# Hybrid conv/mLSTM layer: the second front's x tiles in six buffers, its norms and the down weights' gates spread over the down blocks, the last output tile in halves

### What does this kernel compute?

```python
def reference(x, c, ...):
    mod = silu(c) @ w_ada + b_ada
    sh1, sc1, gt1, sh2, sc2, gt2 = split(mod, 6)
    h = rmsnorm(x, g_norm_mix) * (1.0 + sc1) + sh1
    x = x + gt1 * mixer(h, ...)            # gated conv + chunkwise mLSTM, merged, w_out
    h = rmsnorm(x, g_norm_ffn) * (1.0 + sc2) + sh2
    a, gt = split(h @ w_up)                # each 2816 wide
    x = x + gt2 * ((silu(causal_dwconv(a, conv_ffn_w)) * gt) @ w_down)
    return rmsnorm(x, g_final)
```

### Which lines change?

Six x buffers hold the tiles of stage 1's front: the two from before, two in the second half of region E (the buffers of t3 until then) and two in region F (the buffers of the convolution until then). Six loads are issued before the first down block, the last two as buffers 0 and 1 are read. A norm is no longer split over two jobs: norms 0 and 1 are issued after block 0, norm 2 after block 2, norms 3 and 4 after block 4, norm 5 after block 5, norms 6 and 7 after block 7; the transpositions after blocks 3, 6 and 9. The gates of the second half's weights are issued after blocks 2, 4 and 5 and behind the job, no longer after blocks 2, 3 and 4 and ahead of it. The last tile of stage 1 has the sum of squares of its left half taken after i=0, that of its right half after i=1, and its scaling and store are split into two halves.

```diff
         xs_t = at("F", 0, [128, NTP])
         u_t = at("F", 4160, [128, NTP + 2])
         t3_t = at("F", 8336, [128, NTP])
+        xdn = [at("E", 8320 + i * 4160, [128, D]) for i in range(2)] + [at("F", 12480 + i * 4168, [128, D]) for i in range(2)]
         sgf_t = [at("F", 0, [128, NTP]), at("F", 8336, [128, NTP])]
         Sm = [at("F", 12512 + i * 1024, [128, 4, 128], BF16) for i in range(2)]
         Xs = [at("F", 14560, [128, 4, 257])]
@@ -1241,6 +1242,14 @@
                 S.op("dve", lambda e: e.tensor_tensor(out=wv, in0=wv,
                                                       in1=gt2bc[:, i * 512:(i + 1) * 512].rearrange("p (o n) -> p o n", o=1).to_broadcast([128, kn, 512]),
                                                       op=ALU.mult), reads=[r_wslot[s_], r_gt2], writes=[r_wslot[s_]])
+
+            out_done = []
+
+            def sumsq_half(xv, r_x, half):
+                sq, r_s = stat_col()
+                S.op("act", lambda e: e.activation(out=sqj[:, half * 512:half * 512 + 512], in_=xv[:, half * 512:half * 512 + 512], func=AF.Square, accum_out=sq),
+                     reads=[r_x], writes=[r_sqj, r_s])
+                return sq, r_s
 
             head, tail = tbs[:1], tbs[1:]
             gsl = {}
@@ -1280,7 +1289,7 @@
 
 
             main = [c for c in range(nch) if chunks[c][1] == 128]
-            jobs = hooks.get("during_down", lambda *_: [])([r for gg in r_h2 for r in gg])
+            jobs = hooks.get("during_down", lambda *_: [])([r for gg in r_h2 for r in gg], r_tf + r_as)
             for i in range(2):
                 for c in main:
                     t0 = chunks[c][0]
@@ -1293,20 +1302,38 @@
                     xv = x1v(c)
                     S.op("dve", lambda e: e.tensor_tensor(out=xv[:, i * 512:(i + 1) * 512], in0=psum[:, b, :], in1=xv[:, i * 512:(i + 1) * 512], op=ALU.add),
                          reads=[r_bank[b], r_x1[c]], writes=[r_x1[c]])
+                    last = not first and c == main[-1]
+                    if last and i == 0:
+                        half_sq = sumsq_half(xv, r_x1[c], 0)
+                        base, r_base = stat_col()
+                        S.op("act", lambda e: e.activation(out=base, in_=half_sq[0], func=AF.Identity, scale=1.0 / D, bias=EPS),
+                             reads=[half_sq[1]], writes=[r_base])
                     if i == 1:
-                        rs, r_rs = rms_rstd(xv, [r_x1[c]])
-                        S.op("dve", lambda e: e.scalar_tensor_tensor(out=xv, in0=xv, scalar=rs, in1=gfinbc[:], op0=ALU.mult, op1=ALU.mult),
-                             reads=[r_x1[c], r_rs, r_gfin], writes=[r_x1[c]])
                         orow = chunks[c][2] - 2048
-                        S.dma("sp", y_d[orow:orow + 128, :], xv, reads=[r_x1[c]], writes=[r_y])
-                    elif c in main[2:5]:
-                        dn_tile(1)
+                        if last:
+                            sq1, r_sq1 = sumsq_half(xv, r_x1[c], 1)
+                            sd, r_sd = stat_col()
+                            S.op("act", lambda e: e.activation(out=sd, in_=sq1, func=AF.Sqrt, scale=1.0 / D, bias=base), reads=[r_sq1, r_base], writes=[r_sd])
+                            rs, r_rs = recip(sd, r_sd)
+                            pieces = [(0, 512), (512, D)]
+                        else:
+                            rs, r_rs = rms_rstd(xv, [r_x1[c]])
+                            pieces = [(0, D)]
+                        for a0, a1 in pieces:
+                            r_p = Res("out")
+                            S.op("dve", lambda e: e.scalar_tensor_tensor(out=xv[:, a0:a1], in0=xv[:, a0:a1], scalar=rs, in1=gfinbc[:, a0:a1], op0=ALU.mult, op1=ALU.mult),
+                                 reads=[r_x1[c], r_rs, r_gfin], writes=[r_p])
+                            S.dma("sp", y_d[orow:orow + 128, a0:a1], xv[:, a0:a1], reads=[r_p], writes=[r_y])
+                            out_done.append(r_p)
                     if jobs:
                         jobs.pop(0)()
+                    if i == 0 and c in (main[2], main[4], main[5]):
+                        dn_tile(1)
                 free_w(*si_dn[i])
             for jb in jobs:
                 jb()
-            hooks["out"] = {"B": r_act[0:8], "C": r_act[8:16], "F": r_act[16:22] + r_as, "D": r_x1 + r_tf, "E": r_x1 + r_tf}
+            S.reuse(r_x1, out_done)
+            hooks["out"] = {"B": r_act[0:8], "C": r_act[8:16], "F": r_act[16:22] + r_as + r_xdn, "D": r_x1 + r_tf + r_xdn, "E": r_x1 + r_tf + r_xdn}
 
         sml = [sb(f"sml{i}", [128, 12]) for i in range(2)]
 
@@ -1329,37 +1356,38 @@
         r_pre = r_xnp + r_kwp + [r_bk]
         hooks0 = {"B": r_kwp, "C": r_xt[2:6], "D": r_xnp, "E": r_xnp + [r_bk] + r_xfr, "F": [r for i in range(2) for r in r_hTp[i]]}
         r_h1 = new_h("h1_", LAY[1][2])
-
-        def during_down(olds):
+        r_xdn = RL("xdn", 4)
+
+        def during_down(olds, lines):
+
             for g in range(3):
                 S.reuse(r_h1[g], olds)
+            S.reuse(r_xdn, lines)
             chunks, _, groups = LAY[1]
-            seq, late, held = [], [], []
-            asked = [load_x(chunks[0][2], chunks[0][1])]
-
-            def end():
-                while held:
-                    next(held.pop(0), None)
-
-            for g in range(3):
-                tiles = []
-                for c in groups[g]:
-                    def one(c=c, tiles=tiles):
-                        t0, p, row0 = chunks[c]
-                        i = asked.pop(0)
-                        j = state["xnb"]
-                        state["xnb"] = (j + 1) % 4
-                        tiles.append((xnb[j], r_xnb[j], p))
-                        if c + 1 < len(chunks):
-                            asked.append(load_x(chunks[c + 1][2], chunks[c + 1][1]))
-                        held.append(norm_parts(xt[i][0:p, :], [r_xt[i]], xnb[j][0:p, :], r_xnb[j], p))
-                        next(held[-1])
-                    seq.append([end] + late + [one])
-                    late = []
-                late = [lambda g=g, tiles=tiles: transp(tiles, hT, chunks[groups[g][0]][0], r_h1[g], G1, r_G1, SH1)]
-            seq.append([end])
-            seq.append(late)
-            return [lambda fs=fs: [f_() for f_ in fs] for fs in seq]
+            bufs = [(xt[0][:], r_xt[0]), (xt[1][:], r_xt[1])] + [(xdn[i], r_xdn[i]) for i in range(4)]
+            tiles = [[] for _ in groups]
+
+            def load(c):
+                buf, r_b = bufs[c % 6]
+                S.dma("sp", buf, x_d[chunks[c][2]:chunks[c][2] + 128, :], writes=[r_b])
+
+            for c in range(6):
+                load(c)
+
+            def norm(c):
+                buf, r_b = bufs[c % 6]
+                j = state["xnb"]
+                state["xnb"] = (j + 1) % 4
+                tiles[c // 3].append((xnb[j], r_xnb[j], 128))
+                norm_to(buf, [r_b], xnb[j][:], r_xnb[j])
+                if c + 6 < len(chunks):
+                    load(c + 6)
+
+            def tr(g):
+                transp(tiles[g], hT, chunks[groups[g][0]][0], r_h1[g], G1, r_G1, SH1)
+
+            seq = [(norm, 0, 1), (), (norm, 2), (tr, 0), (norm, 3, 4), (norm, 5), (tr, 1), (norm, 6, 7), (), (tr, 2)]
+            return [lambda q=q: [q[0](v) for v in q[1:]] for q in seq]
 
         hooks0["during_down"] = during_down
         gen = run_stage(0, r_h0, hooks0)
```

### What did one profiled run look like?

How to read it: one execution, slowest core, us unless ns; L and a number is a source line. 1 busy time by engine, 2 the same in 40 slices (tenths; PEclk the granted TensorE clock), 3 DMA queues, 4 the chain that set the end, 5 groups by cost and what they waited for, 6 DMA issues and landing times.

```text
span 1351.2 us, 21433 instructions; the slowest of 8 cores (1340.9 to 1351.2 us)
## 1 busy us (share of the span) xinstructions
PE 1258.2 (93%) x7662; PEld 690.8 (51%) x7662; DVE 684.6 (51%) x1251; ACT 538.7 (40%) x1081; POOL 76.0 (6%) x149
## 2 busy tenths in 40 slices
PE   0688999998989999999989999899999999999997
PEld 0346455666656655666644444445544444444443
DVE  0473342576823356665654413368723465656534
ACT  2465112665522225544433331466522245444202
POOL 1010000000100000000000000000000000000000
PEclk9898999998989999999999999999999999999999
DMA  9978024377593375334263674404437164532603
GB/s 178 234 187 142 10 40 84 51 119 129 97 203 57 69 144 107 63 63 79 40 133 73 177 141 79 77 15 80 101 87 125 23 135 93 91 65 33 108 2 124
DMA packets 35127, 130.37 MB, mean 96 GB/s; under 512 B 2764, under 2 KB 3020, under 8 KB 35024
## 3 DMA queue, kind: packets, MB, share of 16 engines
q0 software_dynamic: 24944, 93.74, 40.5%
q1 hardware_dynamic: 10080, 35.27, 7.8%
HBM read 214.34 MB, written 8.39 MB: 165 GB/s over the span
## 4 chain that ended last, share of the span: by engine, by line
PE 85%; DMA 5%; DVE 5%; issue 2%; ACT 2%; POOL 0%; DVEq 0%; SPq 0%; ACTq 0%; POOLq 0%
PE psum L509 56%; PE psum L1291 11%; PE psum L1146 4%; PE psum L805 4%; DMA wslot<-w_in 3%; PE psum L1387 2%; PE psum L714 2%; PE psum L485 2%; DMA arena<-xin 1%; DVE arena L994 1%; DMA arena<-bada_row 1%; ACT sqj L434 1%; PE psum L867 1%; PE psum L869 0%; PE psum L929 0%
## 5 line engine op out<-in xcount | busy, mean ns | idle before, releaser
L509 PE MATMUL psum<-arena,wslot 128*128 128x512 bf16 (+1 forms) x4640 | 830.2, 338 | 6.1 <-DVE arena L931 3.5
L509 PEld LDWEIGHTS psum<-arena,wslot 128*128 128x128 bf16 x4640 | 451.6, 98 | 354.8 <-issue 15.9
L1220 DVE SCALAR_TENSOR_TENSOR arena<-arena,pcol_t 128x1028 f32<-128x1028 f32 (+1 forms) x88 | 113.2, 1287 | 93.1 <-ACT arena L1217 88.2
L1291 PE MATMUL psum<-wslot,arena 128*128 128x512 bf16 x704 | 154.5, 382 | 1.5 <-ACT arena L489 1.5
L1082 ACT ACTIVATE arena<-psum,pcol_t 128x512 bf16<-128x512 f32 (+1 forms) x80 | 48.0, 603 | 163.1 <-PE psum L509 161.8
L1291 PEld LDWEIGHTS psum<-wslot,arena 128*128 128x128 bf16 x704 | 69.2, 99 | 85.2 <-issue 4.1
L434 ACT ACTIVATE sqj<-arena 128x1024 bf16<-128x1024 f32 (+1 forms) x49 | 51.7, 1055 | 142.0 <-DVE arena L1294 96.4
L1222 ACT ACTIVATE arena<-arena 128x1028 f32<-128x1028 f32 (+1 forms) x44 | 46.6, 1059 | 121.1 <-DVE arena L1220 121.1
L1094 DVE TENSOR_TENSOR arena<-psum,arena 128x512 f32<-128x512 f32 (+1 forms) x40 | 23.4, 586 | 83.4 <-PE psum L509 82.4
L1146 PE MATMUL psum<-wslot,arena 128*128 128x512 bf16 (+1 forms) x272 | 60.3, 379 | 0.2 <-DVE arena L493 0.2
L805 PE MATMUL psum<-wslot,arena 128*128 128x512 bf16 (+1 forms) x272 | 59.3, 379 | 0.0
(11 more groups left out here) (176 smaller groups left out, 1074.3 us busy)
## 6 DMA issues: line engine op xcount, KB each, us to landing
wslot<-w_in POOLq DMA_DIRECT2D x32, 1024.0 KB, 11.0
arena<-xin SPq DMA_DIRECT2D x32, 512.0 KB, 13.8
wslot<-w_ada POOLq DMA_DIRECT2D x12, 1024.0 KB, 13.1
wslot<-w_up_a POOLq DMA_DIRECT2D x10, 1024.0 KB, 10.6
wslot<-w_up_g POOLq DMA_DIRECT2D x10, 1024.0 KB, 12.2
wslot<-w_down POOLq DMA_DIRECT2D x8, 1024.0 KB, 9.0
y<-arena SPq DMA_DIRECT2D x16, 512.0 KB, 2.7
xt<-xin SPq DMA_DIRECT2D x15, 512.0 KB, 6.1
```

What stands on the lines that cost most here:

```text
L509: S.op("pe", lambda e: e.matmul(psum[:, b, 0:n], lhsT=wv[:, k, wcol0:wcol0 + 128], rhs=src[:, k, t0:t0 + n], start=(k == 0), stop=(k == 7) ...
L1220: S.op("dve", lambda e: e.scalar_tensor_tensor(out=t3[:, T0:NT], in0=a_s[:, s_ + T0:s_ + NT], scalar=pcol[:, cw + s_:cw + s_ + 1], in1=t3[ ...
L1291: S.op("pe", lambda e: e.matmul(psum[:, b, :], lhsT=act_t[jj][:, t0:t0 + 128], rhs=wv[:, jj % 8, :], start=(jj == 0), stop=(jj == NFF - 1) ...
```

### How fast was the old version?

| | |
|---|---|
| median of three runs | 1352.63 us |
| profiled execution, its own time | 1352.54 us |
| its span, first to last instruction (core 5, the slowest) | 1351.2 us |
| spans of the eight cores | 1340.9 to 1351.2 us |
| busy: TensorE matmul / VectorE / ScalarE | 93% / 51% / 40% |
| share of TensorE in the chain of work that ended last | 85% |
| granted TensorE clock from 700 to 710 us, and from 710 to 725 us | 0.79 and 0.91 |
| granted TensorE clock from 725 to 760 us | 1.00 |

### What happened to the run time?

Change in run time: -0.4%.

The changed kernel takes 1347.58 us, median of six runs, against 1352.72 us for the kernel before, also the median of six. The ratio is 0.996 with a 95% interval of 0.9946 to 0.9975: faster by 0.4%, about 5 us where 9.3 were forecast. The profiled execution took 1347.92 us; its slowest core is core 6, with a span of 1346.6 us.

A forecast was written before the change was run, and what follows sets the result against it. TensorE was taken to bound the first stage's down projection; gains of 6.8, 1.8, 0.2, 0.5 and perhaps 0.3 us summed to 9.6, taken as 9.3, giving 1343.3 us, between 1341.0 and 1346.5 us.

The forecast's parts named there:

- The waits of the transpositions: First stage's down projection: norms issued at least a block earlier remove the first two waits, gaining 6.8 and 1.8 us.
- the first term: First transposition of the down projection: its idle wait and the clock's fall go, 3.96 + 1.04 + 1.77 = 6.8 us.
- The third transposition: Down projection: the next block's 1.54 us evacuation wait mostly stays, as ScalarE still has a final norm; 0.2 us gained.
- The last tile in halves: Kernel's end: split square and scaling, last store no later and half as large; 0.5 us, perhaps 0.3 us of transfer.
- The rival on record: Down projection: late x tile 2 or weight tile idles TensorE some 15 us, clock down, 1358 us; given little, slower 0.02.

### Why the change brought about 5 us and not 9.3

The main cause of the measured outcome: the first stage's down projection, from its first block to the next stage's gate projections, takes 82.0 us on every core instead of 89.8 us on most of them, and about 3.9 us of those 7.8 are given back, 1.9 us at the very end of the kernel and up to 2.0 us in the second stage. In the profiled executions the slowest core of the kernel before had spent 91.0 us there, 9.0 more than any core after; so between the two slowest cores the difference is 4.6 us.

Against the forecast's sum of 9.6 us (taken as 9.3), 2.8 us went at the end of the kernel, where 0.8 were to be gained and 2.0 were lost, and 2.0 us in the second stage, which the forecast left out. The end is the step that failed; the clock's fall in the second stage is the term that was missing.

**The waits of the transpositions (forecast 6.8 + 1.8 us): the mechanism right, the first term too large for most cores.** It was said that the third tile's norm came too late, behind a gate of 2.28 us on VectorE, and that the wait pulled the clock down. Both waits went. Core 0 of the kernel before, from the first transposition to the start of the second:

```profile
699.28 0.28 PE L485 MATMUL psum<-identb,xnb 128*128 128x128 bf16 x2
703.52 1.59 PE L485 MATMUL psum<-identb,xnb 128*128 128x128 bf16 x22 [3.97 <-DVE xnb L454]
704.91 15.93 PE L1291 MATMUL psum<-wslot,arena 128*128 128x512 bf16 x66
720.67 0.28 PE L485 MATMUL psum<-identb,xnb 128*128 128x128 bf16 x2
```

Laid side by side on core 0, the first transposition with its three blocks takes 15.6 us instead of 21.4, the second 15.6 instead of 17.6. That is 5.8 + 2.0 = 7.8 us. The forecast of 8.6 was read from core 5, where the clock stayed at the low level for 6.8 us around the first wait's end; there the first term measured 7.0 us and the two together 9.0. On one other core the fall was as long, on five it lasted 3.4 us, and one had none. The statement that all cores read show the same waits was true of the idle times and not of the clock behind them. That core 5 was also the slowest, so that its whole 9.0 us counted between the two profiled executions, is luck: the slowest core need not be one with the longer fall.

**Placement, not buffers.** With two x buffers in place of six the down projection still took 82.0 us (one execution, all eight cores within 0.1 us). With nothing but the multiplications of the down weights by the gate moved, in the kernel before, it took 85.95 us. So half the gain is the place of these multiplications and, by difference, the other half the norms'; the early loads carry none of it.

**The third transposition (forecast 0.2 us): nothing.** The wait for its evacuation is 1.72 us where it was 1.54; ScalarE has the final norm of the block before in front of it, as was said.

**The last tile in halves (forecast 0.8 us faster): 1.9 us slower, the step that failed.** The forecast said that the last store starts no later and is half as large. It is half as large, but it starts later: 4.8 us behind the last block's evacuation, where the whole tile's store started 3.4 us behind it. All stores named one common resource as written, so the issuing engine waited for the landing of the first half (1343.20 us) before it issued the second (1343.32 us), though its data were ready at 1341.48 us. Whole tiles come 4.75 us apart and land in 2.6 us, so that wait never showed before. With the resource taken apart alone, the stretch from the last weight load to the end fell from 9.4 to 7.9 us. And one more DMA moved the last store on to the first of twelve completion semaphores; each engine's closing waits go through them in a fixed order, so eleven more waits of 0.106 us on TensorE stood behind the landing. With these waits in order of use as well, the stretch was 6.66 us, against 7.45 for the whole tile. With the last tile put back as a whole it was 7.45 to 7.48 us and the kernel took 1345.4 us, inside the stated range of 1341.0 to 1346.5. The whole tile's store took 2.6 us from issue to landing and a half mostly 2.0 to 2.2, so two halves in series cost more than one whole. The Trainium skill, "DMA: Bandwidth & Descriptors", section "Anatomy of one DMA — SWDGE (gpsimd) path", states that a DMA has a fixed cost of about 2 us, most of it the write receipt of the target memory. The rows here, on the queue of the SyncE engine, agree that most of the time does not shrink with the size (2.6 us to 2.0); what that part consists of no run here shows.

**A term left out: a fall of the clock later on, up to 1.7 us.** At the start of the second stage TensorE stands idle for 1.74 us in both kernels, for the gates of its mLSTM (other work than the down weights' gate). Before, one core of eight lost clock right behind this wait; after, six did, and the sixteen matmuls behind the wait took 5.31 us instead of 3.61 or 3.63. With one more projection issued ahead, the wait and the fall both went on all eight cores and the stretch shrank from 67.5 to 63.8 us, which gave 1342.9 us for the kernel. Why the same wait costs nothing on most cores before and 1.7 us on most after is open. Shown is only that the fall there depends on this wait, that it also comes (five of eight cores) when just the down weights' gate multiplications of the kernel before are moved, and that in the kernel before the seven cores without it had all lost clock at the first transposition some 70 us earlier, while the one core that had not lost any there lost it here. The gain of the first fall may so be paid back at the next wait. The traces of all kernels that keep this wait fit that: of the 49 cores without a fall at the first transposition 42 fell here, of the 7 with one none. That is argued from the pattern, not shown by a run, and nothing here separates it from a mere shift in time between the wait and the clock's other changes. One more fall stands further on, between 856 and 880 us: before it lasted 3.4 us on all eight cores; after it lasted 6.8 us on core 0, which had kept its clock at the gates and now took some 1.1 us longer (504.9 us to the last weight load, the others mostly 503.8). In the six kernels of the experiments 14 of 48 cores have the longer fall. A further 0.3 us comes from one wait for a transposition's evacuation in the second stage's output projection (0.77 instead of 0.43 us between two weight loads); its cause was not looked for.

**The rival on record,** loads that arrive late and hold VectorE and then TensorE for some 15 us, had no part in it: TensorE has no such wait after the change, nor with two buffers in place of six.

### What carries over to other kernels?

When an operation is split so that its second part finishes sooner, follow the part's dependencies to the end: a write marker shared by transfers to different addresses, harmless while they are far apart, puts them in series once they are close, and one transfer more can change which wait comes last. Look for an engine's wait in the order of issue before adding buffers; moving three multiplications behind the norms gave half the gain and four more buffers gave none. Read what a fall of the clock costs from all cores, and count the remaining waits further on, since the clock saved at one can be lost at the next.

### What did the runs show of the hardware?

The same instructions with the same idle time are followed by a fall of TensorE's clock on some cores and not on others: at the wait of 3.97 us for 3.4 us on five cores, for 6.8 us on two and not at all on one; after the wait of 1.74 us on one core of eight in one kernel and on six in the other. After the wait of 1.76 us at the second transposition of the kernel before there was none on any core. The Trainium skill, "Advanced Engine Details and Errata", section "Clock Domains", states that the array's clock is gated to 1.2 GHz when idle. The traces agree as to the level (half of full speed) but not as to the time: on core 6 of the changed kernel the granted clock was 1.00 from 771 to 774 us, which holds most of the wait (it ended at 772.56 us), and 0.54 from 774 to 777 us, where TensorE was busy throughout. A wait on a semaphore that is already met costs TensorE 0.106 us when several stand in a row (1345.388 to 1346.582 us for twelve of them, in the changed kernel). With eleven of these waits ahead of the last landing instead of behind it, the end came 1.2 us earlier. A store of 128x1024 float32 took 2.6 us from issue to landing and one of half the size mostly 2.0 to 2.2 us.
